# Idle matrix products, a second DMA queue at the start, angles on GpSimd and narrower last pieces in an eight-core decoder layer

**Trace summary.** The page is one execution under the profiler, slowest core; times in us unless marked ns, Lnnn a source line. Parts: engine busy times, 40 slices in busy tenths (PEclk is TensorE's granted clock), DMA queues, the critical chain, the costliest instruction groups (busy, mean ns, idle before and its releaser), DMA issues.

```text
span 514.8 us, 9057 instructions; the slowest of 8 cores (512.1 to 514.8 us)
## 1 busy us (share of the span) xinstructions
PE 490.9 (95%) x3512; PEld 458.7 (89%) x3512; DVE 358.6 (70%) x666; ACT 282.6 (55%) x552; POOL 38.0 (7%) x52
## 2 busy tenths in 40 slices
PE   3999999999999999999899999999999999989995
PEld 1669999999999999999899999889989898879983
DVE  1568789787787876889966886565545444567675
ACT  3345485756645566567798757344433344634462
POOL 1000042000000000059600000000000000000000
PEclk9999999999999999999999999999999999989998
DMA  7999983896999999425596820000000000699402
GB/s 215 316 332 318 314 290 129 249 303 186 274 261 272 289 273 302 150 82 164 160 255 209 231 90 1 1 1 0 3 1 1 0 1 1 179 316 350 137 1 82
DMA packets 24370, 86.75 MB, mean 169 GB/s; under 512 B 2950, under 2 KB 3207, under 8 KB 23816
## 3 DMA queue, kind: packets, MB, share of 16 engines
q1 hardware_dynamic: 24328, 86.17, 55.0%
HBM read 83.02 MB, written 3.15 MB: 167 GB/s over the span
## 4 chain that ended last, share of the span: by engine, by line
PE 70%; DVE 13%; DMA 7%; ACT 4%; SPq 3%; issue 2%; DVEq 0%; ACTq 0%
PE psum L1505 19%; PE psum L1509 19%; PE psum L1506 19%; DMA raw_b<-in_xt 4%; DVE w_lo L747 4%; DMA raw<-in_xt 3%; PE psum L1701 3%; DVE lat L1197 2%; DVE ang L1189 2%; PE psum L1685 2%; PE psum L1683 2%; ACT w_hi L840 1%; SPq L658 1%; PE psum L1614 1%; PE psum L1806 1%
## 5 line engine op out<-in xcount | busy, mean ns | idle before, releaser
L1505 PE MATMUL psum<-h_lo,w_hi 128*128 128x256 f32 (+1 forms) x472 | 118.6, 288 | 0.0
L1506 PE MATMUL psum<-h_hi,w_hi 128*128 128x256 f32 (+1 forms) x472 | 117.3, 283 | 0.0
L747 DVE TENSOR_TENSOR w_lo<-raw,w_hi 128x1024 fp32r<-128x1024 f32 (+1 forms) x58 | 74.1, 1278 | 22.2 <-ACT w_hi L840 21.9
L1505 PEld LDWEIGHTS psum<-h_lo,w_hi 128*128 128x128 f32 x472 | 89.1, 189 | 0.0
L1506 PEld LDWEIGHTS psum<-h_hi,w_hi 128*128 128x128 f32 x472 | 88.9, 188 | 0.0
L1509 PE MATMUL psum<-h_hi,w_lo 128*128 128x256 f32 (+1 forms) x472 | 67.6, 285 | 0.8 <-DVE w_lo L747 0.8
L840 ACT ACTIVATE w_hi<-raw 128x1024 fp32r<-128x1024 f32 (+1 forms) x58 | 60.2, 1039 | 11.6 <-PE psum L1509 7.6
L1509 PEld LDWEIGHTS psum<-h_hi,w_lo 128*128 128x128 f32 x472 | 61.6, 188 | 1.2 <-DVE w_lo L747 1.2
L1022 ACT ACTIVATE pt_hi<-psum 128x512 fp32r<-128x512 f32 (+3 forms) x38 | 21.1, 554 | 52.4 <-PE psum L1701 52.4
L1388 DVE TENSOR_REDUCE row_max<-psum 128x1 f32<-128x512 f32 (+3 forms) x40 | 24.4, 610 | 32.0 <-PE psum L1685 19.5
L747 DVE TENSOR_TENSOR w_lo<-raw_b,w_hi 128x1024 fp32r<-128x1024 f32 (+1 forms) x28 | 33.6, 1203 | 12.5 <-ACT w_hi L840 12.3
(11 more groups left out here) (277 smaller groups left out, 1103.9 us busy)
## 6 DMA issues: line engine op xcount, KB each, us to landing
raw<-in_w SPq DMA_DIRECT2D x45, 512.0 KB, 6.0
raw_b<-in_w SPq DMA_DIRECT2D x22, 512.0 KB, 6.6
ada_raw<-in_wada SPq DMA_DIRECT2D x16, 512.0 KB, 17.0
raw<-in_xall SPq DMA_DIRECT2D x10, 512.0 KB, 6.3
raw_f<-in_mo SPq DMA_DIRECT2D x8, 512.0 KB, 16.6
raw_f<-in_wo SPq DMA_DIRECT2D x8, 512.0 KB, 8.0
raw<-in_xt SPq DMA_DIRECT2D x7, 512.0 KB, 19.6
raw_b<-in_wada SPq DMA_DIRECT2D x6, 512.0 KB, 6.7
```

What stands on the lines that cost most here:

```text
L747: return eng.tensor_tensor(out_, x, hi.bitcast(F32), ALU.subtract)
L1505: pe.matmul(out_, a[0], b[1], start=start, stop=False)
L1506: pe.matmul(out_, a[0], b[0], start=False, stop=False)
```

**Starting point.**

| what | value |
|---|---|
| median time of 3 runs | 520.0 us (516.73 to 520.06) |
| the profiled execution's own time | 516.56 us |
| its span, slowest core | 514.8 us |
| TensorE busy | 490.9 us (95%) |
| VectorE busy | 358.6 us (70%) |
| ScalarE busy | 282.6 us (55%) |
| GpSimd busy | 38.0 us (7%) |
| chain of waits | TensorE 70%, VectorE 13%, DMA 7%, ScalarE 4%, SyncE's queue 3%, issue 2% |
| granted TensorE clock, mean | 0.994 |

**Task.**

```python
shift, scale, gate = split(c @ w_ada + b_ada, 3)
h = rms_norm(x, g_pre) * (1 + scale) + shift
a_v, a_b, a_c, a_z, q_lat, kv_lat, k_rope, b_z, gate_a, gate_b = split(h @ w_in)
y_a = (a_b * causal_dwconv3(a_c * a_v) * silu(a_z)) @ w_conv_out
q = rms_norm(q_lat, g_q) @ w_uq              # 8 heads, 128 + 64 rotary
k_nope, v = split(rms_norm(kv_lat, g_kv) @ w_ukv)
# cos, sin of positions * inv_freq turn the rotary parts of q and k
y_b = (silu(b_z) * causal_softmax_attention(q, k, v)) @ w_mla_out
m = sigmoid(gate_a) * y_a + sigmoid(gate_b) * y_b
x = x + gate * rms_norm(m @ w_out, g_post)
```

**Change tried.**

- Start: small loads (constants and three rows) are issued by ScalarE's queue instead of SyncE's; the order of the first loads, and of ScalarE's and VectorE's first work, is other. TensorE runs 27 idle products (ones by identity, result unused) ahead of its first three key products.
- The shift's row: VectorE sums `ada * kw_raw` over the eight parts (16 operations), and TensorE sums the partitions with one product in place of 24; the query squares are summed by VectorE (2 additions) ahead of one product in place of 3.
- Angles: 27 steps on GpSimd, one behind each unit from `v` 0 on, in place of 17 on VectorE; the sines are taken at the last `c`.
- The latents' squares and scaling come some units later.
- Between attention and the output products there are 3 and 4 idle products; the first group of heads that goes without the low part is 2 instead of 4; softmax totals are taken earlier; the weights behind are prepared in another order.
- The last piece of 512 output columns is two of 256, and the Newton step is three operations instead of four (a factor -0.5 goes into `gg`).

```diff
-TURN_STEPS = 2 + len(TWO_PI)
-TAB_STEPS = 2 + 2 * (2 + len(TWO_PI)) + 1
+TURN_STEPS = 2 + 2 * len(TWO_PI)
+TAB_STEPS = 2 + 2 * TURN_STEPS + 1
...
-               ("s0 k0 x0 x1 s1 s2 x2 s3 x3 s4 k1 s5 x4 s6 x5 s7 x6 t0 t1 x7 t2 o0 o1 x8 t3 t4 x9 t5 t6 x10 t7 x11").split()]
+               ("s0 k0 x0 s1 x1 s2 s3 x2 x3 x4 s4 k1 s5 s6 s7 x5 x6 t0 t1 x7 t2 o0 o1 x8 t3 t4 x9 t5 t6 x10 t7 x11").split()]
...
+IDLE_PRODUCTS = {(0, 0): 13, (0, 1): 11, (0, 2): 3}
...
-        if 1 <= i <= KL + 1:
-            _unit("kvb", i - 1)
+        if i == KD // 2:
+            _unit("kvb", 0)
...
-        if j >= 1:
-            _behind("square", 2 * j - 2, 2 * j)
+        if j >= 2:
+            _behind("square", 2 * j - 4, 2 * j - 2)
...
-        if pair == 0:
-            _behind("square", SB - 2, SB)
-        if pair == 1:
+        if pair < 2:
+            _behind("square", SB - 4 + 2 * pair, SB - 2 + 2 * pair)
+        if pair == 2:
             _behind("mean")
-        if pair == 2:
+        if pair == 3:
...
-POS_BEHIND = ("xt", SB - 3)
-TAB_UNITS = range(SB - 5, SB)
+POS_BEHIND = ("w1", 8)
...
+PIECES = [(tb, f * CH, CH) for tb in range(TB) for f in range(2)]
+PIECES[-1:] = [(TB - 1, CH, CH // 2), (TB - 1, CH + CH // 2, CH // 2)]
+ROW_PIECES = [[p for p, piece in enumerate(PIECES) if piece[0] == tb] for tb in range(TB)]
...
-            for n, t in enumerate(START_LOADS):
+            for t in START_LOADS:
                 load_start(t)
-                if n == 0:
-                    sp.dma_start(consts[:], cst).then_inc(cst_in, 16)
-                if n == 3:
-                    load_rows()
...
+            def angles(step):
+                if step == 0:
+                    pool.wait_ge(pos_in, 16)
+                    pool.wait_ge(c_ready, 5)
+                    pool.wait_ge(hlo_ready, KD)
+                    ins = pool.tensor_copy(pos_f[:], pos_i[:])
+                else:
+                    pool.wait_ge(tab_step, step)
+                if step == 1:
+                    ins = pool.tensor_tensor(ang[:], pos_f[:].unsqueeze(2).to_broadcast([P, TABLE, HALF]),
+                                             inv_f[:].unsqueeze(1).to_broadcast([P, TABLE, HALF]), ALU.mult)
+                elif step == TAB_STEPS - 1:
+                    ins = pool.tensor_scalar(ang[:], ang[:], 3.1415925, -3.1415925, ALU.min, ALU.max)
+                elif step > 1:
+                    turn = (2048.0, 1.0)[(step - 2) // TURN_STEPS]
+                    s = (step - 2) % TURN_STEPS
+                    if s == 0:
+                        ins = pool.tensor_scalar(turns[:], ang[:], float(1.0 / (2.0 * np.pi * turn)), ROUND,
+                                                 ALU.mult, ALU.add)
+                    elif s == 1:
+                        ins = pool.tensor_scalar(turns[:], turns[:], -ROUND, 1.0, ALU.add, ALU.mult)
+                    elif s % 2 == 0:
+                        ins = pool.tensor_scalar(part[:], turns[:], -TWO_PI[s // 2 - 1] * turn, 1.0, ALU.mult, ALU.mult)
+                    else:
+                        ins = pool.tensor_tensor(ang[:], ang[:], part[:], ALU.add)
+                ins.then_inc(tab_step, 1)
...
+            for step in range(TAB_STEPS):
+                pool.wait_ge(p_full, unit("v", 0) + step + 1)
+                angles(step)
...
+            act.dma_start(consts[:], cst).then_inc(cst_in, 16)
+            for row, (first, n) in ((gkv, GKV_IN), (hmask, HMASK_IN), (invf, INVF_IN)):
+                act.dma_start(rows_in[0:1, first:first + n], row).then_inc(row_in, 16)
...
-                if k == KD - 2:
-                    prepare(W_TILES[FIRST])
-                key_weight(k)
             act.wait_ge(c_full, 3)
             for row, (first, n) in ((half_mask, HMASK_IN), (inv_f, INVF_IN)):
                 act.activation(row[:], psum[:, 7, first - D:first - D + n], ACT.Copy).then_inc(c_ready, 1)
             act.activation(k_gain[:], psum[:, 7, 0:KL], ACT.Copy).then_inc(c_ready, 1)
-            prepare(W_TILES[FIRST + 1])
-            prepare(W_TILES[FIRST + 2])
+            for k in range(KD):
+                key_weight(k)
+            for f in range(RING):
+                prepare(W_TILES[FIRST + f])
...
-                elif kind == "c" and i == 0:
+                elif kind == "c" and i == KD - 1:
...
+            def key_bias(k):
+                whole = bias_acc[:, 0:KV_LORA].rearrange("p (a n) -> p a n", a=KL), bias_acc[:, KV_LORA:]
+                if k:
+                    dve.wait_ge(bb_ready, 2 * k)
+                for acc, (raw, _) in zip(whole, key_columns(k)):
+                    if k:
+                        ins = dve.scalar_tensor_tensor(out=acc, in0=raw, scalar=ada[:, k:k + 1], in1=acc, op0=ALU.mult, op1=ALU.add)
+                    else:
+                        ins = dve.tensor_scalar(acc, raw, ada[:, 0:1], None, ALU.mult)
+                    ins.then_inc(bb_ready, 1)
...
-                    if i == 1:
-                        for k in range(KD):
-                            ins = dve.tensor_scalar(b_bc[:, k, :], ones[:], ada[:, k:k + 1], None, ALU.mult)
-                        ins.then_inc(bb_ready, 1)
+                    if i == 0:
+                        for k in range(KQ):
+                            wait_free(dve, unit("qlat", k))
+                        dve.tensor_tensor(q_sq[:, 0, :], q_sq[:, 0, :], q_sq[:, 1, :], ALU.add).then_inc(qs_sum, 1)
+                        dve.wait_ge(qs_sum, 1)
+                        dve.tensor_tensor(q_sq[:, 0, :], q_sq[:, 0, :], q_sq[:, 2, :], ALU.add).then_inc(qs_sum, 1)
...
+                    if i < KD // 2:
+                        for k in range(2 * i, 2 * i + 2):
+                            key_bias(k)
...
-                    if i in TAB_UNITS:
-                        first = TAB_UNITS.index(i)
-                        for step in range(first * TAB_STEPS // len(TAB_UNITS), (first + 1) * TAB_STEPS // len(TAB_UNITS)):
-                            angles(step)
...
+                for _ in range(IDLE_PRODUCTS.get((n, k), 0)):
+                    pe.matmul(bank(FIRST - 1)[:, 0:P], ones[:], ident[:], start=True, stop=True)
...
-                    for k in range(KQ):
-                        wait_free(pe, unit("qlat", k))
-                        ins = pe.matmul(o[:, 0:OWN], ones[:], q_sq[:, k, :], start=k == 0, stop=k == KQ - 1)
+                    pe.wait_ge(qs_sum, KQ - 1)
+                    ins = pe.matmul(o[:, 0:OWN], ones[:], q_sq[:, 0, :], start=True, stop=True)
...
-                    _, part_i, width = latent_columns(i)
-                    x = kw_raw[:, part_i]
-                    pe.wait_ge(bb_ready, 1)
-                    for k in range(KD):
-                        ins = pe.matmul(o[:, 0:width], b_bc[:, k, :], x[:, k * width:(k + 1) * width], start=k == 0,
-                                        stop=k == KD - 1)
+                    pe.wait_ge(bb_ready, 2 * KD)
+                    ins = pe.matmul(o[:, 0:KVW], ones[:], bias_acc[:], start=True, stop=True)
...
+            def idle_products(n):
+                for _ in range(n):
+                    pe.matmul(psum[:, 6, 0:P], ones[:], ident[:], start=True, stop=True)
...
+                    if i == SB - 1:
+                        pe.wait_ge(acc_free, SB - 1)
+                        idle_products(3)
...
+            idle_products(4)
             pe.wait_ge(ol_hi_r, KL * SB)
-            for h in range(HEADS // 2):
+            for h in range(2):
...
+                for q, (tb, first, width) in enumerate(PIECES):
+                    m, w = last_rows(k, tb), w_split(j)[0][:, first:first + width]
+                    pe.matmul(psum[:, q, 0:width], m[1], w, start=k == 0, stop=False)
+                    pe.matmul(psum[:, q, 0:width], m[0], w, start=False, stop=False)
```

More of the change, by code:

```diff
@@ L179, in _plan @@
         _unit("gb", j, ("w1", w1 + KD + j))
-        if j in (0, 3, 6):
+        if j == 0:
+            _behind("scale", 0, 4)
+        if j in (1, 4, 7):
             _behind("high", j // 3)
-        if j in (4, 7):
-            _behind("low", j // 3 - 1)
+        if j == 5:
+            _behind("low", 0)
         if j in (1, 2, 4, 5, 7):
@@ L1054, in _ @@
             for tb in range(TB):
-                for f in range(2):
-                    q = 2 * tb + f
+                for q in ROW_PIECES[tb]:
+                    width = PIECES[q][2]
                     act.wait_ge(o_full, q + 1)
@@ L1154, in _ @@
                     key_low(k - 1)
+            key_low(KD - 1)
+            prepare(W_TILES[FIRST])
+            dve.wait_ge(ready, 6)
+            dve.tensor_scalar(mask_b[:], iota_f[:], consts[:, C_ROW:C_ROW + 1], MASKED, ALU.is_gt, ALU.mult).then_inc(ready, 1)
+            shift(0, 1)
             prepare(W_TILES[FIRST + 1])
-            shift(0, 1)
-            key_low(KD - 1)
             shift(1, 2)
@@ L1285, in _ @@
                     newton(r_tok[:], st_t[:, 1, :], st_t[:, 0, :], st_step, 1)
-                    wait_free(dve, unit("kvb", KL))
```

(52 more changed lines are left out.)

107 lines of the change are left out of this document (35 added, 72 removed).

**Predicted.** TensorE was taken to bound the kernel nearly throughout, as long as VectorE keeps up. Gains of 10.8 us, less 2 us taken back for late weight tiles, led from 520.0 to 511.2 us, range 505.5 to 516.5.

**After the run.** Faster: a run takes 0.62% less time than it did.

| what | before | changed |
|---|---|---|
| median time | 518.87 us (12 runs) | 515.36 us (12 runs) |
| ratio | | 0.9938, 95% interval 0.9912 to 0.9964 |
| span of the profiled execution, slowest core | 514.8 us | 512.8 us |
| TensorE busy | 490.9 us | 492.1 us |
| VectorE busy | 358.6 us | 361.3 us |

The change makes the kernel 0.6% faster, about 3.2 us of 518.87 (0.0062 x 518.87), where 8.8 us were forecast; 515.36 lies inside the predicted range of 505.5 to 516.5, but the gain is under half of the forecast one. The ratio leaves out two executions of the changed kernel (526.43 and 526.86 us), in which two cores had a clock of 0.94.

What follows compares the result with a forecast made beforehand.

Steps and rivals of the forecast that it cites:

- The products' worth: Shift's row and query squares: TensorE bounds there, so one product each in place of several gives 5.6 us.
- I take back 2 us for weight tiles that come late: Convolution units: 2 us lost as GpSimd's 27 angle steps and the shift's row sums, about 3 us net, load VectorE.
- The rival named in the prediction: Convolution units: GpSimd slows VectorE by a third, TensorE waits in every unit, 527 us; chance 0.04 for slower by over 1%.
- The start: Kernel start: idle products, a start about 1.5 us sooner by fewer loads, and earlier scale tiles give 2.5 us together.
- Behind attention: After attention, where TensorE idled and its clock was 0.79 for 8 us: idle products hold the clock up, worth 1.5 us.
- Later squares and earlier waits: Around the query products: later squares and fewer waits give 0.5 us.
- The end: End of the kernel: the narrower last piece and the shorter Newton step give 0.7 us.

**Why the prediction was too hopeful.**

The prediction gave 511.2 us as 520.0 less 10.8 plus 2. Measured were 515.36 us, 0.9938 (0.9912 to 0.9964) of the time before, which over 12 runs was 518.87. By stages, as medians of the eight cores of one execution each, the gain was 2.0 us where 8.8 were forecast. Of the difference 3.9 us are GpSimd's steps (5.9 for 2), 2.6 the start, 1.0 the squares and 0.8 the end, and 1.5 came back behind attention.

**The main cause: VectorE and GpSimd get in each other's way while TensorE waits for VectorE.** The change gave GpSimd 27 wide angle steps beside the convolution units, and gave VectorE the sums for the shift's row there. The convolution stage (query latents and convolution units, up to the first product on `qn_lo`) went from 118.6 to 118.8 us, though 5.7 us of products had gone. With the angles back on VectorE in the key blocks, and all the rest of the change in place, it took 112.9 us and the whole kernel 507.65 us; with 24 of the 27 GpSimd steps left out it took 111.6. So having the steps on GpSimd and not on VectorE cost 5.9 us in this stage (118.8 - 112.9), as much as the removed products were worth, and the steps themselves 7.2 (118.8 - 111.6). Of the 7.2, 4.6 us are waits of TensorE for the low weight parts on the slowest core, 3.0 in one piece. Behind that piece the TensorE clock was 0.79 for 8 us, which by that figure costs 1.7 (an estimate, 0.21 x 8). The rest, 0.9, was not traced to anything.

**The products' worth was right.** The prediction said that the shift's row and the query squares give back 5.6 us because TensorE is the limit. By the trace 5.7 us went: three groups of 1.70 us and one of 1.11, each until the next product started, became 0.30 and 0.24. With the angles on VectorE in the key blocks the stage is 5.7 us shorter than before (118.6 - 112.9). With the sums alone, on a chip at a lower clock, the kernel took 0.9929 (0.9903 to 0.9956) of its time before, without waits for the low parts in the stage.

**The step that failed was "I take back 2 us for weight tiles that come late": it was mis-sized, and measured 5.9.** The prediction had the evidence, a subtraction of 2.59 us instead of 1.23 at a time when GpSimd was at work, but took the spreading of the steps, one to a unit, as protection. It isn't, as the steps are 0.67 to 2.51 us long in units of about 3 us: in the stage's middle one often lies beside work of VectorE that a subtraction, and so TensorE, waits for. In the 17 us up to the end of the longest wait three operations of VectorE were stretched by 2.8 us in all, and four of the added sums took another 1.85. What should have been summed is VectorE's load, and in short stretches. It was 52.12 of 65 us before, but 7.75 of 8 between 122 and 130 us, where the longest wait came to stand. Lengthened by GpSimd it was 59.50 of 65 with the angles alone moved, and TensorE still ran through: that kernel's stage was 117.3 us. The sums on top found no room. With the shift's row by products again and the angles on GpSimd, the stage took 117.8 us, less than with the sums. Each part alone gained; together each ate the other's gain. The rival named in the prediction, VectorE slowed by GpSimd until TensorE waits in every unit, was the right mechanism and too large by far: the same 161 operations took VectorE 103.6 us instead of 90.4, 15% and not a third more, and the waits were four, not one in every unit.

The Trainium skill, "SBUF — State Buffer", section "Who interferes with whom", says that VectorE and GpSimd share a port pair under an exclusive lock, that a VectorE instruction with two SBUF inputs and a GpSimd instruction that reads SBUF contend for it, and that whichever issues first has it for the whole instruction while the other is blocked. The trace agrees: the subtraction that overlapped a GpSimd step ended 1.08 us after it, about its whole usual length of 1.22, and the operation with an operand in PSUM stayed at 415 ns. By that rule the one-to-a-unit placement shortens nothing, since an operation of VectorE that starts into a step stands still for the rest of that step.

**The start: 2.5 us forecast, nothing net.** The first split key product came 1.1 us sooner (40.5 to 39.4), but the key blocks behind it took 1.2 us longer (40.6 to 41.8). On core 0 TensorE waited 1.2 us in them for the rows `h_f`, and 0.3 before. The start's gain ended in a wait for other work. Why `h_f` came no sooner was not tested. On another chip the start with the key blocks took 80.1 us in two variants of the changed kernel, and 80.3 and 80.4 on the two full-clock cores of the kernel with the old start and the angles on GpSimd, against 81.2 both before and changed. So there too the new start was worth about 0.3 us, not 2.5, on cores at full clock.

**Behind attention: 1.5 us forecast, 3.0 measured, by another cause.** The prediction credited the idle products with holding up the clock. Before, four cores of eight had a clock of 0.66 or 0.67 between 453 and 458 us, and took 11.4 to 11.8 us for the stage of the heads' values (from the first product on `ol_hi` to the first on `o_lo`); the other four had 1.00 and took 10.3. Without idle products the changed kernel took 7.8 us on most cores. So about 2.5 us (10.3 - 7.8) come from the new order, weights prepared earlier and two heads instead of four without their low part, and 1.1 to 1.5 us, on some cores, from the clock. TensorE runs the same 64 products in this stage before and after; before, a core at full clock waited in it 0.5 us for VectorE's `o_g` and 0.7 for ScalarE's `o_hi`, after the change not at all. Which part of the new order did that was not tested. The idle products themselves fill two waits ahead of this, of 0.8 and 0.9 us, and gain no time there: the attention stage took 145.7 us before and 145.8 after.

**Later squares and earlier waits: 0.5 us forecast, 0.5 us lost** in the stage of gates and queries (107.8 to 108.3), where three variants of this kernel lie between 107.8 and 108.6; nothing can be read from that.

**The end: 0.7 us forecast, nothing net.** The part behind the last product start shrank by 0.7 us (6.5 to 5.8), but that of the last output products grew by 0.8 (21.8 to 22.6). This stage's end is the start of the last product, and this one is now half as long. And 0.3 us of the 0.8 is a wait of TensorE for a weight tile's high part (`f_hi`), which it did not have before.

**What to carry to other kernels.**

Two changes that each use an engine's spare time can't be summed: add up the load of the engine that both lean on, with the stretching that one brings to the other, before either is credited. Work moved to GpSimd is not free for VectorE: it belongs in a stretch where VectorE works from PSUM or has slack, and here the key blocks on VectorE itself were the better place by 7.7 us of median time (515.36 to 507.65, on different chips; the stage itself shows 5.9). When TensorE is the limit, look at the engine that feeds it, and take its busy share over windows of a few units, not over a stage: 52.12 of 65 us hid 7.75 of 8. A full window is a warning and not yet a wait, as VectorE was busy for 7.82 and 7.86 of 8 us with the angles on VectorE too, and TensorE ran through; what counts is how many operations get done in it.

**What the runs showed of the hardware.**

VectorE and GpSimd did not share, they took turns: a subtraction of 1.22 us became 2.45, ending 1.08 us after GpSimd's instruction, and GpSimd's step, 1.43 us elsewhere, took 2.51 when VectorE had begun 0.01 us earlier. Operations with an operand in PSUM kept their 415 ns. One with a single tile from SBUF did not: of seven `cv_t<-u_t` (TENSOR_SCALAR, 128x256) the three that began inside a step of over 1.1 us took 797 to 987 ns, the other four 352 to 356.

TensorE's clock need not fall at a gap: in the changed kernel without its idle products core 0 waited 0.9 and 0.9 us behind attention and stayed at 1.00, and core 5 waited 0.7 and 0.9 us and had 0.84 there. With idle products in place (the changed kernel) the clock was still 0.73 between 20 and 25 us on core 2, behind a wait of 2.7 us for the scaled weights.
